# Quarter projection steps between the parts of the modulation's weights

## The edit

`project` gets a range of entries of `PARTS[p]`. Its two waits stand only ahead of entry 0, and `h_used` is counted up only behind the last entry. `piece(b, n)` is two entries, a quarter of a step (six matmuls). In the bands 1 to 3 a piece follows each part from part 3 on, so 13 of the 16 pieces stand behind parts; two more follow that of the sixteenth part, and the last piece of a band stands behind the turn of the modulation row. All matmuls and transfers are the same as before, and those of each bank keep their order.

```diff
-            def project(p, k):
+            def project(p, k, first=0, last=None):
...
-                pe.wait_ge(sm("h_ready"), g + 1)
-                pe.wait_ge(sm("w_lo_ready"), t + 1)
+                if first == 0:
+                    pe.wait_ge(sm("h_ready"), g + 1)
+                    pe.wait_ge(sm("w_lo_ready"), t + 1)
                 seen = 0
-                for mi, part, bank, c0, evictions in PARTS[p]:
+                for mi, part, bank, c0, evictions in PARTS[p][first:last]:
...
-                mm.then_inc(sm("h_used"), 1)
+                if last is None or last == len(PARTS[p]):
+                    mm.then_inc(sm("h_used"), 1)
...
+            LAG = 3
+
+            def piece(b, n):
+                project(0, 4 * (b - 1) + n // 4, 2 * (n % 4), 2 * (n % 4) + 2)
+
...
-                    if b > 0 and k % 4 == 3:
-                        if b == 1 and k == 3:
+                    if b > 0 and k >= LAG:
+                        if b == 1 and k == LAG:
                             pe.wait_ge(sm("rstd_evicted"), 1)
-                        project(0, 4 * (b - 1) + k // 4)
+                        piece(b, k - LAG)
+                if b > 0:
+                    for n in range(KT - LAG, KT - 1):
+                        piece(b, n)
 
                 pe.wait_ge(sm("ada_row_ready"), 4 * (b + 1))
...
                 mm.then_inc(sm("mod_done"), 1)
+                if b > 0:
+                    piece(b, KT - 1)
```

## The computation

```python
shift, scale, gate = jnp.split(jax.nn.silu(c) @ ada_w + ada_b, 3, axis=-1)
shift_c, scale_c, gate_c = jnp.split(jax.nn.silu(c_ctx) @ ada_w + ada_b, 3, axis=-1)
h = _rmsnorm(x, norm_g) * (1.0 + scale[:, None]) + shift[:, None]
hc = _rmsnorm(ctx, norm_g) * (1.0 + scale_c) + shift_c
uc_ssm = hc @ in_w[:, POOL_WIDTH:MIX_WIDTH]
...
proj = h @ in_w        # u_pool, u_ssm and z are its columns
u_ssm = proj[..., POOL_WIDTH:MIX_WIDTH]
```

## The kernel as it stood

| | |
|---|---|
| time, median of 3 runs | 795.24 us (792.25 to 816.79) |
| profiled execution, its time | 792.51 us |
| its span, slowest core (core 4) | 790.7 us |
| spans of the 8 cores | 780.6 to 790.7 us |
| PE busy | 611.3 us, 77% of the span |
| DVE busy | 533.9 us, 68% |
| ACT and POOL busy | 210.4 us (27%) and 303.7 us (38%) |
| DMA, mean over the span | 192 GB/s, 151.77 MB |
| `ada_buf` loads | 64 of 512 KB, all in the first 190 us |

### Its profile

The page is one execution under the profiler, slowest core; times in us unless marked ns, Lnnn a source line. Parts: engine busy times, 40 slices in busy tenths (PEclk is TensorE's granted clock), DMA queues, the critical chain, the costliest instruction groups (busy, mean ns, idle before and its releaser), DMA issues.

```text
span 790.7 us, 12592 instructions; the slowest of 8 cores (780.6 to 790.7 us)
## 1 busy us (share of the span) xinstructions
PE 611.3 (77%) x5008; PEld 406.4 (51%) x5008; DVE 533.9 (68%) x809; ACT 210.4 (27%) x378; POOL 303.7 (38%) x423
## 2 busy tenths in 40 slices
PE   1566877877879999897977792778486687699994
PEld 0011545555657776786865451555275577244441
DVE  5431939681639995999857999997989987700104
ACT  1621303031525443432312120232142134210101
POOL 1000000000013508177488889889888562000000
PEclk9985798998789999999997987789799989799998
DMA  8989686765188897520736653258557541699971
GB/s 228 327 270 283 214 261 214 247 214 155 29 209 244 252 278 199 133 75 21 238 111 169 201 156 131 78 161 218 176 146 219 153 156 43 194 300 325 326 269 53
DMA packets 98292, 151.77 MB, mean 192 GB/s; under 512 B 10805, under 2 KB 74293, under 8 KB 96313
## 3 DMA queue, kind: packets, MB, share of 16 engines
q1 hardware_dynamic: 85754, 136.29, 56.9%
q0 software_dynamic: 1728, 8.39, 3.4%
q10 hardware_dynamic: 10752, 6.29, 3.4%
HBM read 136.26 MB, written 10.49 MB: 186 GB/s over the span
## 4 chain that ended last, share of the span: by engine, by line
PE 40%; DVE 32%; DMA 19%; SPq 5%; issue 2%; ACT 1%; DVEq 0%; ACTq 0%
DMA ada_buf<-in_ada_mod 10%; PE ps L492 7%; PE ps L493 6%; PE ps L494 6%; PE ps L624 4%; DMA y<-in_xT 4%; DMA w<-in_out_w 3%; DVE sred L1328 3%; DVE TV L1302 3%; DVE TV L1303 2%; DVE F L1304 2%; PE ps L655 2%; DVE TV L1315 2%; DVE h_lo L1154 2%; PE ps L532 2%
## 5 line engine op out<-in xcount | busy, mean ns | idle before, releaser
L492 PE MATMUL ps<-h_hi,w_hi 128*128 128x512 f32 (+1 forms) x384 | 146.6, 382 | 28.5 <-DVE h_lo L1154 26.3
L493 PE MATMUL ps<-h_lo,w_hi 128*128 128x512 f32 (+1 forms) x384 | 142.5, 371 | 0.0
L494 PE MATMUL ps<-h_hi,w_lo 128*128 128x512 f32 (+1 forms) x384 | 141.3, 368 | 0.0
L492 PEld LDWEIGHTS ps<-h_hi,w_hi 128*128 128x128 f32 x384 | 76.6, 199 | 54.5 <-DVE h_lo L1154 24.0
L494 PEld LDWEIGHTS ps<-h_hi,w_lo 128*128 128x128 f32 x384 | 76.3, 199 | 12.0
L493 PEld LDWEIGHTS ps<-h_lo,w_hi 128*128 128x128 f32 x384 | 76.6, 200 | 10.9
L645 PE MATMUL ps<-ident,ET 128*128 128x128 f32 x128 | 22.9, 338 | 66.0 <-DVEq L1326 63.2
L1434 POOL DMA_DIRECT2D w_raw<-in_w_ssm x8 | 4.5, 558 | 170.8 <-PE ps L494 170.5
L1154 DVE SCALAR_TENSOR_TENSOR h_lo<-y,mod,h_hi 128x1024 fp32r<-128x1024 f32 x48 | 69.8, 1454 | 0.0
L586 PE MATMUL ps<-w,h_own 128*128 128x512 f32 x128 | 61.0, 622 | 0.0
L532 PE MATMUL ps<-ada_buf,cs 128*2 128x256 f32 x512 | 43.3, 446 | 22.9 <-DMA ada_buf<-in_ada_mod 21.1
(11 more groups left out here) (248 smaller groups left out, 1112.1 us busy)
## 6 DMA issues: line engine op xcount, KB each, us to landing
ada_buf<-in_ada_mod SPq DMA_DIRECT2D x64, 512.0 KB, 6.8
gate_w<-in_ada_gate SPq DMA_DIRECT2D x32, 512.0 KB, 6.9
w<-in_w_z SPq DMA_DIRECT2D x32, 512.0 KB, 5.5
w<-in_out_w SPq DMA_DIRECT2D x32, 512.0 KB, 13.3
y<-in_xT SPq DMA_DIRECT2D x8, 1280.0 KB, 19.6
w<-in_w_pool SPq DMA_DIRECT2D x16, 512.0 KB, 6.2
w<-in_glu_w SPq DMA_DIRECT2D x16, 512.0 KB, 17.6
w_raw<-in_w_ssm SPq DMA_DIRECT2D x48, 128.0 KB, 4.4
```

The costliest lines, as they stand in the source:

```text
L492: pe.matmul(dst, wh, ah, start=start, stop=False, skip_group_check=True)
L493: pe.matmul(dst, wh, al, start=False, stop=False, skip_group_check=True)
L494: return pe.matmul(dst, wl, ah, start=False, stop=stop, skip_group_check=True)
```

## Expected

The prediction took the modulation weights' transfer (10% of the span) as the costliest item, with PE waiting for parts in the first pass. Wins of 17.0 us less 8.0 and 1.5 gave 7.5: 793.9 to 786 us, range 778 to 797.

## Timing with the edit

The edit saved 1.1% of the run time.

| | before | after |
|---|---|---|
| time, median | 794.47 us (4 runs) | 786.49 us (4 runs, 784.70 to 786.85) |
| ratio after / before | | 0.989, 95% interval 0.9851 to 0.9928 |
| profiled execution, its time | 792.51 us | 786.41 us |
| span of the slowest core | 790.7 us (core 4) | 784.6 us (core 6) |
| mean of the eight spans | 785.3 us | 778.5 us |

The account below looks back on a forecast made before the run.

Parts of the forecast that it names:

- The start: Time assumed for the kernel before: 793.9 us, half way between its profiled execution, 792.51, and its median, 795.24.
- lone parts: Weight parts 4 to 15 of each band, used singly between pieces, cost 0.73 us each; 8.0 us lost over three bands.
- (a): PE's waits for modulation weight parts in the three bands, won back by quarter steps between parts: 12.3 us.
- (b): Third band's step from 180.85, slow after the longest wait, returns to full-clock length: 0.9 us won.
- (c): Each band's last quarter step hides in PE's wait for h_lo behind the turn: 1.27 us each, 3.8 us won.
- What stays of the waits: Two parts a band still wait about 0.25 us each time w_raw is loaded: 1.5 us in all.
- The floor by DVE: DVE's tables and ada_row copies in band 2 keep the next turn 33 to 34 us away; not reached.
- Length of the bands: Sign expected in the new profile: 36 to 38 us between turns of the modulation row.
- The slowest core: Core 4 falls from 790.7 to about 783 us; core 1, at 786.0 before, expected near or under it.
- the queue's limit: Rival: parts still land in 8.7 us, one each 2.35 us, leaving 0.6 us of gain, 793.3 us; chance 0.20.
- The cheap part: Rival: using parts singly between pieces costs nothing, 15.5 us won, 778.4 us; chance 0.08.
- The clock: Rival: parts between pieces keep PE at 1.2 GHz, some 54 us lost, 840 us; chance 0.08.

Follow-up runs that it names:

- e2: Changed kernel with each band's last quarter step put back ahead of the turn of the modulation row; 792.5 us, ratio 0.9957 to the kernel before.
- e1: Kernel before, whole steps kept behind every fourth part, only each band's last quarter step moved behind the turn; 790.7 us, ratio 0.9946.
- e5: Kernel before with a quarter of the data in each modulation weight part from band 1's part 4 on; only bands read, mean 103.3 us against 115.0.
- e6: Changed kernel with a quarter of the data in each modulation weight part from band 1's part 4 on; only bands read, mean 106.1 us against 107.6.
- e4: Changed kernel with three quarter steps behind the turn instead of one; 779.8 us, ratio 0.9802 to the kernel before.
- e7: Changed kernel with half steps behind pairs of parts and three quarter steps behind the turn; only bands read, mean 99.7 us.
- e12: The changed kernel, unaltered, run again on the chip of e8, e10 and e11's comparison; only bands read, mean 107.5 us.
- e8: e7 with the context's part of DVE's tables moved from band 2's end to band 3's; only bands read, mean 96.6 us.
- e10: e4 with the context's part of DVE's tables moved from band 2's end to band 3's; ratio 0.9770 to the kernel before.
- e11: e8 run again, same kernel; ratio 0.9754 to the kernel before, bands 96.8 us.
- e9: e2 with six unused matmuls, about 1.3 us, in the wait behind the turn from band 2 on; bands 111.7 us, ratio 1.0265 not read.
- e3: Changed kernel with half steps behind every second part instead of quarter steps behind each; 784.8 us, ratio 0.9866 to the kernel before.

## Looking back

### Why the prediction was right, and which of its terms were off

- **Time and sign**: 786.0 us forecast, 786.49 measured, same within 2%. Part of that closeness is luck. The 7.5 us were core 4's, whose span fell by 10.0, to 780.7 us where about 783 was forecast; the slowest core's fell by 6.1, and the median time by 8.0. The start, put at 793.9 us half way between two numbers, was measured at 794.47.
- **How the gain divides**: not as forecast. By the terms the quarters between parts bring 13.2 - 8.0 - 1.5 = 3.7 us and the moved quarter 3.8. In the mean of the cores' bands the first brings 2.1 us (e2 against before) and the second 5.3 to 6.0 (e2 against after, e1 against before). In time the two are nearer, 0.43% and 0.54%, with intervals that overlap. What the spacing wins from the waits the lone parts nearly take back: 11.7 - 1.5 - 3 x 2.75 = 2.0 us.
- **(a) The waits for parts, 12.3 + 0.9 us on core 4**: e5 gave 14.3 us on core 4 and 11.7 in the mean of the cores. Right in kind and nearly in size, with the clock's share in it, as (b) had it. The terms were core 4's, which had waited 10.4 us where the mean core had 8.6; the mean core had less to win.
- **(c) The last quarter behind the turn, 3.8 us**: mis-sized. It is worth 4.3 us by its own length (1.45 us a band at equal clock, e2 against after), because it is a quarter with two long entries and not the mean one. And it is worth some 1 us more through the clock, a term that the prediction did not have: there the clock stood only among the rivals, as a loss.
- **The lone parts, 0.73 us each, 8.0 us in all**: right. The cadence in the trace after is 7.84 us for four where the terms give 7.81, and e6 against e5 at equal clock gives 2.75 us a band, where the terms give 2.7.
- **What stays of the waits, 1.5 us**: right in size. It is 1.5 us by e6 in the mean of the cores, about a third of it the clock; the waits for parts in the trace are 1.0 us in the mean, 1.9 on core 4.
- **The floor by DVE**: right, not reached in the changed kernel, and met in e4 and e7 at 33.3 to 33.4 us.
- **Length of the bands, 36 to 38 us**: too long for many. Core 4's second band has 36.75 us, but the bands at full clock have 34.2. All of the forecast's bands carried the cold first step of the earlier trace rows.
- **The slowest core**: I expected core 4 or 1 to end last; in the profiled execution it is core 6, in the other three core 3 or 2. Core 4 gained 10.0 us, 8.5 in its bands and 0.85 in an earlier first turn (75.60 against 76.45), which the change does not touch. Core 6 gained 2.7 in its bands and kept 0.8 of it. What it gave back lies behind the fourth turn, where the rest of the span went from 594.4 to 596.2 us. That rest changed by anything from -3.2 to +3.8 us on the eight cores, +0.7 in the mean, though the change only puts a quarter into a wait there, so which core ends last is not read from the bands.
- **The rivals**: the queue's limit is out (e6). The cheap part is out (the cadence; e6 against e5). The clock did not fall through the pieces: the step's first part starts at the lower level where it did before, and no more (0.99 from 124.80 to 149.00 on core 4).

The Trainium skill, TensorE: Matmul & The Clock Gate, "Loop structure matters more than you think", would have matmuls back to back and no long waits for a DMA between them, as PE goes cold there. The trace of before agrees at the step from 180.85 in the earlier trace rows: behind the group with the longest waits its first matmul takes 0.80 us, where that of a step at full clock takes 0.50, and the step 5.97 us instead of 5.08. In the changed kernel the rule did not turn against the pieces, because the spacing makes most of the waits vanish (1.9 us on core 4, from 10.4). The prediction called the waits in its stretch from 64 to 67 us long, as the reason for the 0.50 there. They are short, 0.2 to 0.4 us, and the long ones, 2.8 us each, stand ahead of it at 53.74 and 61.30; the clock was at the lower level already.

### What to carry to other kernels

When a ring of a few buffers feeds short work, and long work stands between its turns, the ring runs dry during the long work: cut the long work and put a piece behind each buffer. Price the switch first, from three intervals around a short operation that stood alone (here 0.73 us, against 0.51 in a row of four), since it took about 8 of the 10 us that the spacing won back, and pairs cost less. Most of the gain here came from somewhere plainer, a quarter of a step moved from ahead of a wait into it (5.3 to 6.0 of 7.4 us in the bands). Then ask what else fits into the wait that stays: here two more quarters behind the turn were worth about as much as the whole change, until DVE's table work, which the longer bands had hidden, became the floor.

### What the runs showed of the hardware that I had not expected

PE's granted clock in a band depends on what fills the wait behind the turn, and not in one step. With a wait for `h_lo` of 4.03 us (e2, e5) none of 32 bands stayed at 2.4 GHz throughout, and none of the 16 of the kernel before, with 2.6 to 4.0 us. With 3.24 us and the changed kernel's order (after, e12, e6) 20 of 48 did. With 0.8 us at most (e4, e7, e8, e10, e11) 72 of 80 did, and in all 80 the step behind the turn began at 1.00; in the other eight the clock was lower elsewhere in the band, some of them behind waits of 1.5 to 2.9 us for a part or for `ada_row`. A band at 1.00 is 1.4 us shorter than one at 0.95 and 2.6 us shorter than one at 0.91 (34.2, 35.6, 36.8 us), in the same program and the same run. The length of the wait isn't all of it, since e9 left 2.5 us and held the clock in only 3 of 16, and e3, with 2.7 to 3.2 us, in none. In e1, with 0.7 to 3.2 us for `h_lo` but waits for parts in the same stretch, it was 4 of 16. What else decides is open; e9 was the only run made for it.
